# Weighed rows of tile t+1 ahead of the residual of tile t+2 in TensorE's order at the end of a mixture-of-experts layer

## The diff under test

In the loop over the four tiles the residual step, with its wait, moves from behind the weighed rows of tile t (as residual t+2) to before those of tile t (as residual t, from t = 2 on). The order on TensorE was r0 r1 w0 r2 w1 r3 w2 w3 and is now r0 r1 w0 w1 r2 w2 r3 w3 (r for residual, w for weighed rows). The wait of a residual is for the same sum as before.

```diff
             weighed(0, ident, X1b[:, 0, :], True)
             weighed(1, ident, X1b[:, 1, :], True)
             for t in range(TS):
+                if t >= 2:
+                    pe.wait_ge(z_summed, t - 1)
+                    weighed(t, ident, X1b[:, t, :], True)
                 pe.wait_ge(token_rows_in[t], 16 + 64)
                 weighed(t, diag0[:, t, :], Y[:, t, 0, :], False).then_inc(z_begun, 1)
-                if t < TS - 2:
-                    pe.wait_ge(z_summed, t + 1)
-                    weighed(t + 2, ident, X1b[:, t + 2, :], True)
```

## The computation

```python
wg, gidx = lax.top_k(p_g, 1)
we, eidx = lax.top_k(jax.nn.softmax(logit_in, axis=-1), TOP_K)
we = we / we.sum(-1, keepdims=True)
weights = (wg * we).astype(h.dtype)
...
# y_l[token] = sum of its two experts' rows, each times its weight
xl = _ln_affine(ALPHA * xl + mod_l[5][:, None, :] * y_l, ln_f_g[i], ln_f_b[i])
```

## The kernel as it stood

| what | before |
|---|---|
| median of three runs | 2067.17 us (2065.91 to 2073.73) |
| profiled execution, its own time | 2066.75 us |
| its span | 2064.9 us |
| mean granted clock of TensorE | 0.918 |
| TensorE busy in the span | 1766.5 us (86%) |
| VectorE busy | 681.8 us (33%) |
| last VectorE instruction begins | 2055.84 us |

### Its profile

The page is one execution under the profiler, slowest core; times in us unless marked ns, Lnnn a source line. Parts: engine busy times, 40 slices in busy tenths (PEclk is TensorE's granted clock), DMA queues, the critical chain, the costliest instruction groups (busy, mean ns, idle before and its releaser), DMA issues. The chain is left out here.

```text
span 2064.9 us, 28158 instructions
## 1 busy us (share of the span) xinstructions
PE 1766.5 (86%) x10722; PEld 1017.5 (49%) x10723; DVE 681.8 (33%) x1130; ACT 426.2 (21%) x756; POOL 264.8 (13%) x320
## 2 busy tenths in 40 slices
PE   4789999999999999989999728939876939998874
PEld 0267787777777545557887722313322303332222
DVE  4051111111689128984233541202211202221125
ACT  0261113322224236663121400000000000000001
POOL 0000002210025100000000221202211202221110
PEclk8999999999999998999999559979988969999997
DMA  9955445456662520004212459999999998999945
GB/s 404 400 196 207 172 172 206 189 210 243 245 244 88 204 123 1 1 1 183 82 62 79 179 181 393 401 371 367 395 400 396 399 363 343 395 387 395 395 183 199
DMA packets 149138, 508.60 MB, mean 246 GB/s; under 512 B 11920, under 2 KB 11936, under 8 KB 114896
## 3 DMA queue, kind: packets, MB, share of 16 engines
q1 hardware_dynamic: 138992, 484.00, 60.8%
q0 software_dynamic: 9888, 23.64, 3.0%
q10 hardware_dynamic: 192, 0.05, 0.0%
HBM read 485.07 MB, written 31.74 MB: 250 GB/s over the span
## 5 line engine op out<-in xcount | busy, mean ns | idle before, releaser
L868 PE MATMUL banks<-arena 128*32 128x512 f32 x3072 | 375.6, 637 | 129.8 <-DMA arena<-in_w_up 127.9
L868 PEld LDWEIGHTS banks<-arena 128*32 128x32 f32 x3072 | 98.6, 114 | 361.8 <-issue 358.9
L605 PE MATMUL banks<-lat_high,in_high 128*128 128x512 f32 x576 | 231.5, 402 | 11.1 <-DVE ctx_low L1200 9.6
L605 PE MATMUL banks<-lat_high,in_low 128*128 128x512 f32 x576 | 227.1, 394 | 0.0
L605 PE MATMUL banks<-lat_low,in_high 128*128 128x512 f32 x576 | 226.3, 393 | 0.0
L1186 DVE TENSOR_TENSOR in_low<-arena,in_high 128x2048 fp32r<-128x2048 f32 x36 | 86.6, 2406 | 334.0 <-ACT in_high L967 334.0
L889 PE MATMUL banks<-arena 128*32 128x512 f32 x1568 | 180.1, 599 | 2.1 <-DVE arena L1521 1.1
L1507 DVE COPY arena<-banks 128x512 f32<-128x512 f32 x48 | 33.3, 693 | 448.6 <-PE banks L868 448.6
L559 PE MATMUL banks<-arena 128*32 128x512 f32 x768 | 106.7, 661 | 44.8 <-DMA arena<-in_w_mod 44.8
L605 PEld LDWEIGHTS banks<-lat_high,in_high 128*128 128x128 f32 x576 | 108.5, 188 | 57.6 <-issue 28.0
L605 PEld LDWEIGHTS banks<-lat_low,in_high 128*128 128x128 f32 x576 | 108.6, 189 | 23.6
(11 more groups left out here) (292 smaller groups left out, 2307.2 us busy)
## 6 DMA issues: line engine op xcount, KB each, us to landing
arena<-in_w_mod SPq DMA_DIRECT2D x96, 1024.0 KB, 9.3
arena<-in_w_down SPq DMA_DIRECT2D x88, 1024.0 KB, 14.4
arena<-in_w_gate SPq DMA_DIRECT2D x88, 1024.0 KB, 14.2
arena<-in_w_up SPq DMA_DIRECT2D x88, 1024.0 KB, 15.3
arena<-in_w_in SPq DMA_DIRECT2D x36, 1024.0 KB, 4.8
arena<-in_w_out SPq DMA_DIRECT2D x16, 1024.0 KB, 5.6
arena<-expert_rows SPq DMA_DIRECT2D x16, 512.0 KB, 9.3
arena<-in_x SPq DMA_DIRECT2D x4, 1024.0 KB, 10.0
```

Source lines behind the costliest of these rows:

```text
L605: mm = nc.tensor.matmul(bank[u][:, :], w[:, k, :], x_[k // 4][:, k % 4, :], start=(k == 0 and i == 0), stop=(k == KD - 1 and i == 2))
L868: mm = nc.tensor.matmul(bank[2][i * B:(i + 1) * B, :], xgT[:, k, :], WGU[s][:, c, n, kk * DE:(kk + 1) * DE], start=(k < 2), stop=(k >= KD ...
```

## Measured

The kernel now needs 0.51% less time.

The changed kernel takes 2058.73 us (median of 18 runs, 2053.25 to 2062.68) against 2067.65 us (18 runs, 2060.97 to 2073.73) for the kernel before: 8.92 us between the medians. The ratio of the two kernels is 0.9949 with a 95% interval of 0.9938 to 0.9960. Of 2067.65 us that is 8.3 to 12.8 us less, and 10.5 in the middle; the difference of the medians lies inside it. The prediction was 2059.1 us, range 2056.8 to 2064.0.

The account below looks back on a forecast made before the run. Over the four tiles VectorE was taken to bound the kernel, idling only for TensorE. Removing its waits brings the last sum about 8.1 us earlier: 2067.17 - 8.1 = 2059.1 us, range 2056.8 to 2064.0.

Parts of the forecast that it names:

- VectorE's two waits lie on the path that ends last: VectorE idles for TensorE 6.07 us before tile 1's sum and 2.52 us before tile 2's, on the chain ending last.
- What follows the last sum: After tile 3's sum: same VectorE work and one store, so the roughly 8.1 us gained is all still there at the end.
- The rows of tile 1 have landed when TensorE gets to them: Loads take 5.4 us a tile, so tile 1's rows land near 2019 us; its weighed rows can start at 2019.7.
- The pause that was feared: Tile 1's load lands a microsecond or two late; TensorE's pause brings the low clock back, losing some 3 us of gain.
- TensorE without a pause runs at full clock, 3.4 us a step: TensorE busy without a break from 2013.57 us; each step of eight matmul records takes about 3.4 us.
- the way to slower: TensorE stays at low clock through five steps, 6.8 us each; kernel ends near 2073 us; chance of slower 0.04.
- The sum, 8.1 us: VectorE sums tiles 1, 2, 3 at 2024.9, 2032.4, 2039.8 us, the last instead of 2047.93: about 8.1 us earlier.
- The ceiling is the 8.59 us of idle time: The gain cannot exceed VectorE's 8.59 us of idle time between the tile sums.
- The chance of 0.10 for a gain over 0.5%: Whole kernel: over 0.5% faster would need 10.3 us, more than all idle time, so only scatter brings it; chance 0.10.

Follow-up runs that it names:

- only the second swap: Kernel before with only the weighed rows of tile 2 moved ahead of residual 3; 2063.86 us against 2068.36, ratio 0.9980.

## Looking back

### Why the prediction was right, and which of its steps was not

The main cause: in the old order TensorE had to do the residual of a later tile, which itself waited for VectorE to read the banks, before the weighed rows that VectorE wanted next. VectorE therefore stood idle twice, 6.07 and 2.52 us in the first trace of the old kernel. With the weighed rows first, both waits are zero, and first to last sum of the four tiles takes 19.35 us instead of 28.13. The kernel takes 2058.73 us instead of 2067.65, ratio 0.9949 (0.9938 to 0.9960).

**VectorE's two waits lie on the path that ends last and go one by one: right.** With only the weighed rows of tile 1 put ahead of residual 2, the first wait was gone and the second stayed at 2.52 us, with a ratio of 0.9963 (0.9948 to 0.9979). With only those of tile 2 put ahead of residual 3, the second was gone and the first stayed, at 4.65 us, with 0.9980 (0.9968 to 0.9991). The two gains, 0.37% and 0.20%, add to 0.57%, beside 0.51% for both swaps together. What follows the last sum stayed as it was, also as forecast: 16.97 us before and 16.92 after.

**The rows of tile 1 have landed when TensorE gets to them: right but for 0.26 us.** The estimate put them 5.4 us after those of tile 0. TensorE took up tile 1 at 2015.87, which is 5.42 us after it began tile 0; it had been done with tile 0 a little sooner, as the clock rose earlier than in the trace before (5.16 us for the eight records and not 6.12), and waited 0.26 us. The sum of tile 1 began at 2020.76, when VectorE came free, and did not wait for it. The pause that was feared, with some 3 us lost, did not come.

**TensorE without a pause runs at full clock, 3.4 us a step: right.** The granted clock was 1.00, which is 2.4 GHz, over all of the 17.5 us behind tile 0, in both traces of the changed kernel. A call of eight records took 3.5 us (17.43 us for five), and the way to slower, five calls at the low clock, did not show.

**The sum, 8.1 us: a little small, by VectorE's period.** The times given for the sums of tiles 1, 2 and 3 (2024.9, 2032.4, 2039.8) have 7.4 to 7.5 us between them. In the trace it is 7.16 us, twice 0.3 less, and that makes most of the 0.7 us between 8.1 and the 8.78 us of the two traces. The trace before had the period already: its last two sums, at 2040.76 and 2047.93 us, are 7.17 us apart.

**The number was closer than the sum: in part luck.** The forecast of 2059.1 us and the median of 2058.73 differ by 0.4 us. But the forecast was taken off a median of three runs, 2067.17, where eighteen gave 2067.65, and it priced one execution of the old kernel. The ratio puts the gain at 10.5 us, between 8.3 and 12.8, and 8.1 us lies just below that.

**"The ceiling is the 8.59 us of idle time": wrong.** That was one execution's idle time (6.07 + 2.52). In two more executions of the unchanged old kernel the same waits made 11.93 and 7.17 us, and first to last sum took 31.48 and 26.71 us, so the gain against 19.35 us is 12.13, 8.78 or 7.36 us by the trace taken, 9.4 on average. The difference is TensorE's clock. Behind a pause of 2.71 us the granted clock was 0.50 in one execution and stayed at 1.00 in another, and the two steps behind the pause took 10.20 and 7.13 us; behind the second pause the three steps took 12.26 and 10.57 us. The chance of 0.10 for a gain over 0.5% was put on that ceiling; the ratio came out at 0.51% faster, with an interval on both sides of 0.5%.

**Is the gain then the clock, and not the order? No.** With the residual of tile 1 moved into TensorE's first pause and the order otherwise old, the clock stayed at full over the steps behind it, and the wait before the sum of tile 1 was still 5.11 us; the kernel's time did not move (ratio 0.9996, 0.9979 to 1.0013). In the execution of the old kernel whose clock stayed at full behind both pauses, its waits were 7.17 us; the low clock adds 0 to 4.8 us to that by the execution (11.93 - 7.17, which is also what the two bursts of the longest one took more: 3.07 and 1.69 us).

**The 4.07 us ahead of the first sum: most likely not the change's.** With the old order the first sum began at 2016.12, 2019.80 and 2025.49 us in three traces, with one of the swaps alone at 2024.70 and 2017.71, and in the changed kernel at 2015.73 and 2013.79, the two earliest. But both profiled executions of the changed kernel (2053.89 and 2051.93 us) are at the short end of its 18 runs (2053.25 to 2062.68). By estimate its median, less the 36.3 us from first sum to the end of the span and the 1.9 us between span and time, puts the first sum near 2020.5 us, and its 18 runs between 2015.1 and 2024.5; the same for the kernel before, 2067.65 - 45.1 - 1.9, gives 2020.7 (45.1 us is its first trace's; with the mean of its three traces it is 2020.0). This is argued and not shown: against the 9.4 us between first and last sum the ratio's interval leaves room for some 3 us more. What moves that stretch by 10 us from one execution to the next was not tried.

In each trace TensorE kept its program order: the weighed rows of tile 1, whose operands were there, never went ahead of a residual that waited. The Trainium skill says so in "PSUM — Partial Sum Buffer", section "Engine vs sequencer instructions": matmuls start and complete in program order. The traces agree: in the first trace of the old kernel the last load of tile 1's rows, issued at 2009.93 us, landed 9.0 us later, at 2018.9, and no matmul ran between 2019.7 and 2022.4 us.

### What to carry to other kernels

TensorE's matmuls ran in program order here, so a step that waited for a buffer to come free also held up everything behind it. Put first what the next engine is waiting for and what has its operands already, and the refill of the buffer after it, as long as the refill still ends in time (here TensorE was done with the last tile 1.8 us before VectorE took it up). Price such a wait from more than one trace: where the clock of the engine waited for may fall behind that engine's own pauses, the wait of one execution (8.59 us here) can be 7.17 or 11.93 us in the next. And compare the stretch that the change touches, not the spans, which moved by 14 us between two executions of one kernel.

### What the runs showed of the hardware

TensorE's clock after a pause of 2.6 to 2.7 us isn't fixed by the kernel. With the old order it was low behind the first pause in two of three traces and behind the second in one of three; the same kernel in the same place ran at 0.50 or at 1.00. With only the second swap made it stayed at 1.00 behind the first pause, and with the residual of tile 1 in the first pause it fell behind the second, so that it was low behind four of eight such pauses. One low spell cost 1.4 to 3.1 us of burst: 8.55 and 10.20 against 7.13 us for sixteen records, 12.26 and 12.18 against 10.57 us for twenty-four. In the changed kernel, which has no such pause, it was 1.00 from tile 1's rows on in both traces.

The Trainium skill, in "TensorE: Matmul & The Clock Gate", Part 1 on the clock gate, says that the clock has two levels, and that the point at which it rises differs between runs of the same kernel. The traces agree: in three executions of the kernel before, the eight records of tile 0's rows took 6.12, 6.02 and 5.29 us, and the sixteen behind the first pause 8.55, 10.20 and 7.13 us. The Trainium skill, on the same page under "Loop structure matters more than you think", says that VectorE reading the banks between output tiles does not cool TensorE when the next matmuls follow at once. The traces of the changed kernel agree: VectorE read the banks while forty records followed at 1.00. In the old order they did not follow at once, as the next residual waited 2.71 us for VectorE, and the clock was low behind that pause in two of three traces.
